# mLSTM value products with the value block stationary, and the read-out ahead of the next head's weights

## What was changed

The value block (128 keys x 65 columns) becomes the stationary operand, and the weights of one key tile stream in over all the query tiles that the direction allows, 512, 384, 256 or 128 columns at a time; four products make a direction. The result is turned, 65 rows by 512 positions, so ScalarE copies it from PSUM to a buffer (in columns of the projection that are no longer needed), and TensorE transposes it back in four blocks of 128 positions. ScalarE makes this copy of head h-1 ahead of the exponentials of head h. VectorE now does the exponents of head h, then the read-out of head h-1, then the weights of head h. Products in the bank order grow by two for each head.

```diff
+    m.vT = m.hm[0:HD + 1, :, 0:S].rearrange("p (b d) c -> p b d c", b=2)
...
                 pe.wait_ge(K.ml_weights, 2 * (h - 1) + dir + 1)
                 n = E.take()
                 E.wait_bank(n)
+                keys = range(T) if dir == 0 else range(T - 1, -1, -1)
+                for i in keys:
+                    lo, hi = ml_tiles(dir, i)
+                    mm = pe.matmul(E.bank(n)[0:HD + 1, P * lo:P * hi], m.v1[:, i, h - 1, :], m.W[:, b, dir, i, P * lo:P * hi],
+                                   start=(i == keys[0]), stop=(i == keys[-1]))
+                E.filled(mm, n)
+            for dir in range(2):
+                n = E.take()
+                E.wait_bank(n)
+                E.wait_evacuated(n - 2, n - 1)
                 for t in range(T):
-                    keys = [i for i in range(T) if ml_tiles(dir, i)[0] <= t < ml_tiles(dir, i)[1]]
-                    for i in keys:
-                        mm = pe.matmul(E.bank(n)[:, (HD + 1) * t:(HD + 1) * (t + 1)], m.W[:, b, dir, i, P * t:P * t + P],
-                                       m.v1[:, i, h - 1, :], start=(i == keys[0]), stop=(i == keys[-1]))
-                E.filled(mm, n)
+                    tr = pe.transpose(E.bank(n)[:, (HD + 1) * t:(HD + 1) * (t + 1)], m.vT[:, b, dir, P * t:P * t + P],
+                                      K.ident[0:HD + 1, 0:HD + 1])
+                E.filled(tr, n)
...
 def act_mlstm(E):
...
             E.n += 2
+        if h >= 1:
+            for dir in range(2):
+                n = E.take()
+                E.wait_filled(n)
+                E.evacuated(s.activation(m.vT[:, (h - 1) % 2, dir, :], E.bank(n)[0:HD + 1, :], ACT.Copy), n)
+            E.n += 2
+        if h < MLH:
             for dir in range(2):
                 s.wait_ge(K.ml_exponents, 2 * h + dir + 1)
...
 def dve_mlstm(E):
...
-    first = E.n
-    exponents(0)
-    v.wait_ge(K.ml_act, 4)
-    L(v.tensor_scalar(m.ex, m.ex, 1.0, None, ALU.add))
-    L(v.reciprocal(m.ex, m.ex))
     for h in range(MLH):
+        first = E.n
+        exponents(h)
+        if h:
+            read_out(h - 1, E.n + 2)
+            E.n += 4
+        else:
+            v.wait_ge(K.ml_act, 4)
+            L(v.tensor_scalar(m.ex, m.ex, 1.0, None, ALU.add))
+            L(v.reciprocal(m.ex, m.ex))
         weights(h, first)
-        if h:
-            read_out(h - 1, values)
-        first = E.n
-        if h + 1 < MLH:
-            exponents(h + 1)
-        values = E.n
-        E.n += 2
-    read_out(MLH - 1, values)
+    read_out(MLH - 1, E.n + 2)
+    E.n += 4
```

More of the change, by code:

```diff
@@ L1845, in act_mlstm @@
                 ins.then_inc(K.ml_exps, 1)
-        if h >= 1:
-            E.n += 2
 def dve_mlstm(E):
@@ L1938, in read_out @@
         L(v.tensor_tensor(m.hs[:, :, HD * h:HD * h + HD], m.hs[:, :, HD * h:HD * h + HD], m.norm[:, 0, :, 0:HD], ALU.add))
-    first = E.n
-    exponents(0)
-    v.wait_ge(K.ml_act, 4)
-    L(v.tensor_scalar(m.ex, m.ex, 1.0, None, ALU.add))
-    L(v.reciprocal(m.ex, m.ex))
-    for h in range(MLH):
-        weights(h, first)
-        if h:
-            read_out(h - 1, values)
-        first = E.n
-        if h + 1 < MLH:
-            exponents(h + 1)
-        values = E.n
-        E.n += 2
-    read_out(MLH - 1, values)
+    for h in range(MLH):
+        first = E.n
[7 more added lines that the diff above has]
+            L(v.reciprocal(m.ex, m.ex))
+        weights(h, first)
+    read_out(MLH - 1, E.n + 2)
+    E.n += 4
     dve_head_norm(E, m.hs, m.hsq, m.gates, MLH)
```

## What the kernel has to compute

```python
def mlstm_direction(q, k, v, ig, f_pre):
    ...
    dmat = jnp.where(causal, bcum[..., :, None] - bcum[..., None, :] + ig[..., None, :], -jnp.inf)
    inter = bcum + m_prev[..., None]
    m_t = jnp.maximum(jnp.max(dmat, axis=-1), inter)
    s_intra = jnp.einsum('bhnld,bhnsd->bhnls', q, k) * jnp.exp(dmat - m_t[..., None])
    a_inter = jnp.exp(inter - m_t)
    num = a_inter[..., None] * jnp.einsum('bhnld,bhnde->bhnle', q, c_prev) + jnp.einsum('bhnls,bhnse->bhnle', s_intra, v)
    den = a_inter * jnp.einsum('bhnld,bhnd->bhnl', q, n_prev) + jnp.sum(s_intra, axis=-1)
    out = num / jnp.maximum(jnp.abs(den), jnp.exp(-m_t))[..., None]

def mlstm_mixer(q, k, v, o_pre, i_pre, f_pre, i_bias, f_bias, norm_w):
    ...
    hs = head_rms((h_fwd + h_bwd).transpose(0, 2, 1, 3)).reshape(b, s, ML_WIDTH)
    out = hs * norm_w.astype(jnp.float32) * jax.nn.sigmoid(o_pre.astype(jnp.float32))
```

## Baseline

| | |
|---|---|
| time, median of 3 runs | 3053.69 us (3047.45 to 3056.21) |
| the profiled execution | 3051.41 us, span 3049.6 us |
| mean granted TensorE clock | 0.928 of full speed |
| busy over the span | PE 2756.1 us (90%), DVE 971.5 us (32%), ACT 389.8 us (13%), POOL 110.6 us (4%) |
| the chain that ended last, by engine | PE 73%, DMA 11%, DVE 10%, issue 3% |
| the mLSTM products in the span | scores of the first head from 1812.4 us, last values to 1891.9 us |

### Profiler output for the unedited kernel

How to read it: one execution, slowest core, us unless ns; L and a number is a source line. 1 busy time by engine, 2 the same in 40 slices (tenths; PEclk the granted TensorE clock), 3 DMA queues, 4 the chain that set the end, 5 groups by cost and what they waited for, 6 DMA issues and landing times.

```text
span 3049.6 us, 29529 instructions
## 1 busy us (share of the span) xinstructions
PE 2756.1 (90%) x11772; PEld 1552.6 (51%) x11772; DVE 971.5 (32%) x2237; ACT 389.8 (13%) x778; POOL 110.6 (4%) x207
## 2 busy tenths in 40 slices
PE   7989799999979799999948989948998999999998
PEld 3556454545435554545324656448884464444443
DVE  1345522111254421111353327485424224001003
ACT  1124100000000200000001311122110020000000
POOL 1000000000010000000001000103200000000000
PEclk9998899999999799999979975968868999999999
DMA  8210389999961599999934020003103231122120
GB/s 307 83 58 7 152 335 428 428 429 428 428 258 42 228 403 428 428 428 428 420 86 104 5 75 0 15 12 71 38 21 139 96 110 56 55 83 75 64 83 28
DMA packets 125212, 561.35 MB, mean 184 GB/s; under 512 B 26236, under 2 KB 49004, under 8 KB 100417
## 3 DMA queue, kind: packets, MB, share of 16 engines
q1 hardware_dynamic: 109552, 505.27, 41.5%
q0 software_dynamic: 11264, 39.09, 4.1%
q10 hardware_dynamic: 4304, 15.73, 1.3%
HBM read 525.42 MB, written 34.65 MB: 184 GB/s over the span
## 4 chain that ended last, share of the span: by engine, by line
PE 73%; DMA 11%; DVE 10%; issue 3%; PEld 1%; ACT 1%; POOL 0%; SPq 0%; PEldq 0%; DVEq 0%; POOLq 0%; ACTq 0%
PE products L991 11%; PE products L211 11%; PE products L2530 10%; DMA ring<-in_expert_w_up_dram 8%; PE products L2626 7%; PE products L980 6%; PE products L607 5%; PE products L1010 5%; PE products L163 3%; PE products L2015 2%; PE products L414 2%; PE products L431 2%; PE products L2084 1%; DMA arena<-in_expert_w_down_dram 1%; PE products L2105 1%
## 5 line engine op out<-in xcount | busy, mean ns | idle before, releaser
L211 PE MATMUL products<-ring,xT 128*128 128x512 f32 (+3 forms) x960 | 373.6, 551 | 17.1 <-DVE arena L178 10.7
L2530 PE MATMUL products<-xT,ring 128*128 128x512 f32 x640 | 282.1, 602 | 3.8 <-issue 2.2
L211 PEld LDWEIGHTS products<-ring,xT 128*128 128x128 f32 x960 | 177.6, 198 | 210.4 <-issue 197.8
L991 PE MATMUL products<-ring,arena 128*64 128x512 f32 x1056 | 240.2, 594 | 37.5 <-DMA ring<-in_expert_w_up_dram 19.3
L980 PEld LDWEIGHTS products<-arena 128*128 128x128 f32 x2048 | 236.7, 195 | 39.5 <-issue 24.3
L980 PE MATMUL products<-arena 128*128 128x128 f32 x2048 | 242.8, 280 | 14.5 <-DVE arena L1355 14.5
L1010 PE MATMUL products<-arena 128*64 128x512 f32 x544 | 230.1, 602 | 0.0
L991 PE MATMUL products<-arena 128*64 128x512 f32 x992 | 227.3, 595 | 1.3 <-DVE arena L1390 1.3
L2626 PE MATMUL products<-ring,arena 128*128 128x512 f32 x512 | 221.8, 594 | 2.8 <-DVE arena L2652 2.3
L1010 PE MATMUL products<-ring,arena 128*64 128x512 f32 x480 | 215.7, 603 | 6.5 <-DMA arena<-in_expert_w_down_dram 6.5
L2530 PEld LDWEIGHTS products<-xT,ring 128*128 128x128 f32 x640 | 122.7, 193 | 162.3 <-issue 160.0
(11 more groups left out here) (417 smaller groups left out, 2723.0 us busy)
## 6 DMA issues: line engine op xcount, KB each, us to landing
ring<-in_expert_w_gate_dram SPq DMA_DIRECT2D x34, 2048.0 KB, 16.3
arena<-in_expert_w_down_dram SPq DMA_DIRECT2D x34, 2048.0 KB, 18.1
ring<-in_expert_w_up_dram SPq DMA_DIRECT2D x32, 2048.0 KB, 21.5
arena<-in_expert_w_up_dram SPq DMA_DIRECT2D x32, 2048.0 KB, 18.0
arena<-in_expert_w_gate_dram SPq DMA_DIRECT2D x30, 2048.0 KB, 13.6
ring<-in_expert_w_down_dram SPq DMA_DIRECT2D x30, 2048.0 KB, 13.8
ring<-in_w_ff_dram SPq DMA_DIRECT2D x16, 2048.0 KB, 8.0
expert_rows<-arena ACTq DMA_DIRECT2D x28, 512.0 KB, 10.6
```

What stands on the lines that cost most here:

```text
L211: mm = E.eng.matmul(E.bank(n)[:, 0:width], xT[:, k, P * t:P * t + P], w[:, k, 0:width], start=(k == 0), stop=(k == KD - 1))
L991: out.append(E.eng.matmul(bank[SB * i:SB * i + SB, :], m.xsT[:, k, SB * u:SB * u + SB], w[:, k, :], start=(k == 0), stop=(k == KD - 1)))
L2530: mm = E.eng.matmul(E.bank(n)[:, 0:tokens], w[:, k, P * c:P * c + P], xT[:, k, :], start=(k == 0), stop=(k == KD - 1))
```

## Measured

Change in run time: -0.47%.

| | before | after |
|---|---|---|
| time, median of 12 runs each | 3053.10 us (3047.45 to 3071.64) | 3042.14 us (3028.31 to 3057.05) |
| ratio, 95% interval | | 0.9953 (0.9932 to 0.9975): 7.6 to 20.8 us less |
| the profiled execution, its span | 3051.41 us, 3049.6 us | 3047.53 us, 3045.7 us |
| mean granted clock of that execution | 0.928 | 0.929 |
| first scores to the start of the product behind the barrier | 1812.33 to 1915.57: 103.2 us | 1823.87 to 1914.46: 90.6 us |

What follows compares the result with a forecast made beforehand. TensorE at half clock was taken to set the mLSTM stage's pace. 13 us of added cost against 17 to 19 us back from a higher clock gave about 5 us faster: 3048.5 us, range 3038 to 3064.

Steps and rivals of the forecast that it cites:

- At the same clock the turned values gain nothing; copy and transposes cost 8 us: mLSTM value products: turned 36 us against 34.9 at the same clock; 32 transposes add 7 us, ScalarE's copy about 1 us.
- The read-out ahead of the weights exposes 5 us in the last head: Last mLSTM head: its products wait for the previous read-out; 5 of VectorE's 8.0 us for weights and read-out are exposed.
- The clock rises in the second half of the values: mLSTM turned values stream 128 rows for 9 us: full clock in their second half, the transposes, part of the next scores.
- 17 to 19 us come back: mLSTM stage and the projection behind: a higher TensorE clock returns 17 to 19 us against 13 us of added cost.
- 10 in two head periods: mLSTM stage: the higher clock saves about 5 us in each of two head periods.
- 5 in the other heads' values and transposes: mLSTM stage: the higher clock saves some 5 us in the values and transposes of the other heads.
- 2 behind: Transposes and projection behind the mLSTM heads: the higher clock saves 2 us.
- forecast 13: mLSTM stage: without a change of clock, the transposes, copy and last head's wait make the kernel 13 us slower.
- If the clock never rises, 3067 us: mLSTM stage, strongest way to slower: clock never rises or falls at once, all 13 us stay; over 0.3% slower: 0.17.

## Looking back

### Why the prediction had the mechanism right and the gain too small

The forecast was 3048.5 us, about 5 us faster, most likely within 0.3%; it came out 0.47% faster (ratio 0.9953, interval 0.9932 to 0.9975), 12.6 us in the traces of the mLSTM stage, from the first scores to the first product behind the barrier (103.2 us before, 90.6 changed).

**The cause.** The change wins because its value products stream 128 rows for several microseconds at a time, and after such streams TensorE's clock stands at full speed instead of half. The scores of the last two heads, which nobody touched, went from 7.19 to 3.70 us each, at a granted clock of 1.00 instead of 0.50. With the turned products cut to 64 rows (half of the keys left out of every sum), all else equal, the clock stayed at 0.50 and the kernel took 1.0044 of the time before, the stage 115.3 us. With the old products kept and zeros filled into the score and broadcast operands up to 128 rows, it took 0.9942, the stage 88.5 us against 103.2 before and 90.6 changed. So the turned form saves no time of its own: at half clock a head's values take 8.79 us in either form (turned, with 64 rows), at full clock 4.52 us turned and 4.58 us not. What it brings is the clock. The old products contract 128 rows too, but with 65 columns streamed at a time 17.1 us of them without a break stayed at 0.50; the turned ones, 128 rows with up to 512 columns, saw it rise.

**"At the same clock the turned values gain nothing; copy and transposes cost 8 us."** Right in kind, too high: with the values cut to 64 rows, and so at half clock throughout, the changed sequence took 1.45 us more a head, 5.8 us in all. A transpose was priced like a 128 x 128 load with 65 columns streamed, 0.218 us; at half clock it took 0.17 (5.5 us for 32).

**"The read-out ahead of the weights exposes 5 us in the last head."** Right: 5.67 us in the changed kernel, 4.52 us with VectorE's new order alone put into the old kernel (one run), whose periods from one head's values to the next's did not move (19.6 us). The order is a pure cost there. Putting the old orders of VectorE and ScalarE back into the changed kernel removed the wait but saved nothing in all (ratio 0.9955): 6.0 us went into the first head's period, where the transposes waited 2.11 us for ScalarE and the clock fell; that the one brought the other is not shown.

**"The clock rises in the second half of the values."** Right for the first turned values, which took 6.24 us: it rose 3.5 us into them. The basis was a look at a stretch of transposes on 128 rows that had brought the clock up while 22 us of busy streaming on 64 and 4 rows had not, and it carried. The 64-row products that were said to run on at 1.00 "later" stand 126 us before that stretch, behind other transposes; that such products keep a clock came out all the same. The Trainium skill (TensorE: Matmul & The Clock Gate, Part 1) says that the gate goes by how busy the engine has lately been. Busy in the profile's sense doesn't agree: TensorE was busy 22.00 of 22 us at 0.50 before the change, and 11.00 of 11 us at 0.50 with the values cut to 64 rows; here the measurement decides.

**"17 to 19 us come back": the step that failed.** The terms of the forecast themselves add up to 17 us (10 in two head periods, 5 in the other heads' values and transposes, 2 behind). The difference between the stage with the values on 64 rows and that of the changed kernel, 115.3 - 90.6 = 24.7 us, is what the clock gave back. Of it 16.2 us lie in the two middle head periods (21.0 to 12.9 us each), for which the forecast had 10: it let the clock last only through part of the next scores, and it lasted through all of them and the broadcasts behind (3.70 and 1.98 us, where 7.19 and 3.77 were). The rest gave 8.5 us, forecast 7. Against it stood 12.1 us of cost (115.3 - 103.2), forecast 13. That these lie so close is in part luck: copy and transposes cost less than forecast, and 1.2 us in the projection behind, which got its clock later, was no term of the sum. The difference is 12.6 us where 5 were forecast.

**"If the clock never rises, 3067 us."** With the values on 64 rows it never rose before the projection, and the kernel took 1.0044 times the 3054.04 us of before measured beside it, which is 3067.5 us (8 to 19 us more than before; the median of its own five runs was 3070.17).

### What to carry to other kernels

Look at the granted clock of a stretch before counting its instructions: this stage was busy nearly all the time at 0.50, and it had 24.7 us to give there and nothing in the form of its value products. Where products contract few rows, filling the operands up to 128 rows with zeros changes no product's columns and adds no product; in this kernel, where those products stream 512 columns, it was worth as much as the rewritten products (0.9942 and 0.9953 of the time before), without their copy and transposes. And cost a change also in the work behind it: of this gain 10.6 us lay in scores and broadcasts that the change didn't touch. A stage of 100 us in a kernel whose other stages change their clock from one execution to the next is best compared by itself.

### What the hardware showed that was not expected

- Rows of zeros do for the clock: it rose to 1.00 3.1 us after the first scores began, with half of their rows zero on both operands.
- 128 rows alone did not do: with 65 columns streamed at a time, 17.1 us of the old value products without a break stayed at 0.50.
- 64-row products kept a clock that they did not raise: the scores of 3.70 us ran through at 1.00 behind 128-row values, while 7.19 us of the same scores and 3.77 us of broadcasts, over and over, stayed at 0.50. Behind the scores and the 1.98 us of broadcasts on 4 rows the clock fell in one head (0.63 over 1860 to 1864 us) and not in the next (1.00 over 1868 to 1877).
- Unchanged code took 11.3 us longer in one execution than in another, at a lower clock: the first layer's window attention began at 223.6 and 224.0 us, and the projection behind it at 288.8 and 300.5 us. What set the clock apart is not shown.
